# Experts in 25 slots of two 64-row halves instead of 32 slots of 128 rows, with a token table built from one-hot products

## The edit

A slot (now 25 of them) is a pair of 64-row halves, and each half belongs to one expert. The products of a slot are split into two: rows 0 to 63 with the weights of the upper half's expert where they were loaded, rows 64 to 127 with a copy of the lower half's expert's weights, each into its own half of the PSUM partitions. The copies are made once per slot: w1 and w3 half by ScalarE and half by VectorE (2048 elements a partition each), w2 by GpSimd (2048 elements a partition). The copies lie in the room of the output projection's weights. The table of row numbers is made of 18 small products of one-hot matrices in PSUM; the scatters and the way through memory are gone. The loads of w1 and w3 wait for the hidden product, that of w2 for the output product. The diff, cut:

```diff
-SLOTS = (2 * N_TOK + NE * (P - 1)) // P
-
+HALF = P // 2
+HALVES = (2 * N_TOK + NE * (HALF - 1)) // HALF
+SLOTS = -(-HALVES // 2)
+FULL = N_TOK // HALF
 WB = 3
 YB = 4
 SW = SLOTS + 2
+HOT = 2 * TILES
...
+        low13 = wo[:, 0:4, :].rearrange("p k n -> p (k n)").rearrange("p (k n) -> p k n", n=2 * DE)
+        low2 = wo[:, 6:8, :]
...
                 def load_expert(e, free=None):
 
 
                     if free is not None:
-                        waits(sp, seen, (ps_out.sem, free + 1))
+                        waits(sp, seen, (ps_hid.sem, free + 2))
                     for k, w in enumerate(("moe_w1", "moe_w3")):
                         sp.dma_start(w13[:, bass.ds(e % WB * KD, KD), k * DE:(k + 1) * DE],
                                      t[w][0, bass.ds(e, 1), :, :].rearrange("o (k p) f -> p (o k) f", p=P)
-                                     ).then_inc(w_in.sem, 16)
+                                     ).then_inc(w13_in.sem, 16)
+                    if free is not None:
+                        waits(sp, seen, (ps_out.sem, free + 2))
                     sp.dma_start(w2[:, bass.ds(e % WB * (DE // P), DE // P), :],
                                  t["moe_w2"][0, bass.ds(e, 1), :, :].rearrange("o (k p) n -> p (o k) n", p=P)
-                                 ).then_inc(w_in.sem, 16)
+                                 ).then_inc(w2_in.sem, 16)
                     if free is not None:
-                        waits(sp, seen, (w_in.sem, w_in.at(e, 48)))
+                        waits(sp, seen, (w13_in.sem, w13_in.at(e, 32)), (w2_in.sem, w2_in.at(e, 16)))
...
-                sp.wait_ge(cleared, 3)
-                sp.dma_start(t["tok_at"].rearrange("(p s) o -> p (s o)", s=SW), zi[:, :]).then_inc(tab0, 16)
                 sp.wait_ge(rt_dve, SX_DONE)
-                sp.dma_start(t["slot_expert"][:, :], sxi[0:1, :]).then_inc(sx_out, 16)
-                sp.wait_ge(scat, 16 * 2 * TILES)
-                sp.dma_start(tok[:, :], t["tok_at"].rearrange("(p s) o -> p (s o)", s=SW)).then_inc(tok_in, 16)
-                sp.wait_ge(sx_out, 16)
-                w_in.wait(sp, WB)
+                w13_in.wait(sp, WB)
+                w2_in.wait(sp, WB)
                 with sp.Fori(WB, NE) as e:
-                    load_expert(e, sp.value_load(t["slot_expert"][0:1, bass.ds(e + (SW - WB), 1)],
-                                                 min_val=0, max_val=SLOTS))
+                    load_expert(e, sp.value_load(sxi[0:1, bass.ds(e + (2 * SLOTS - WB), 1)], min_val=0,
+                                                 max_val=2 * SLOTS))
...
-                pe.matmul(hid[0][:, 0:N * NE], tri[:, :], A[:, :, :].rearrange("p n e -> p (n e)"),
-                          start=True, stop=True)
-                pe.matmul(hid[0][:, 256:256 + N * NE], ones[:, :], A[:, :, :].rearrange("p n e -> p (n e)"),
-                          start=True, stop=True).then_inc(rt_pe, 1)
+                pe.matmul(hid[0][:, 0:(N + 1) * NE], tri[:, :], A[:, :, :].rearrange("p n e -> p (n e)"),
+                          start=True, stop=False)
+                for n in range(N):
+                    last = pe.matmul(hid[0][:, (n + 1) * NE:(N + 1) * NE].rearrange("p (n e) -> p n e", e=NE), ones[:, :],
+                                     A[:, n:n + 1, :].to_broadcast([P, N - n, NE]), start=False, stop=n == N - 1)
+                last.then_inc(rt_pe, 1)
+                for c in range(HOT):
+                    T = P if c % N < PT else N_DEC
+                    if c % 3 == 0:
+                        pe.wait_ge(rt_dve, HOT_DONE + c // 3)
+                    last = pe.matmul(hTp[:, 0:SLOTS], hot[0:T, c, :], named[0:T, c, :], start=c == 0, stop=c == HOT - 1)
+                last.then_inc(rt_pe, 1)
                 pe.wait_ge(rt_dve, SX_DONE)
...
                 def hidden_rows(j, s, e):
                     a_xT.wait(pe, j, 1)
                     d_xT.wait(pe, j, 1)
-                    w_in.wait(pe, e, 48)
+                    w13_in.wait(pe, e, 32)
+                    pe.wait_ge(a_w13, j + 1)
+                    pe.wait_ge(d_w13, j + 1)
                     for k in range(KD):
-                        last = pe.matmul(hid[s][:, :], xT[:, k, :], w13[:, bass.ds(e % WB * KD + k, 1), :].rearrange(
-                            "p o n -> p (o n)"), start=k == 0, stop=k == KD - 1)
-                    last.then_inc(ps_hid.sem, 1)
+                        first, last = k == 0, k == KD - 1
+                        pe.matmul(hid[s][0:HALF, :], xT[:, k, 0:HALF], w13[:, bass.ds(e % WB * KD + k, 1), :].rearrange(
+                            "p o n -> p (o n)"), start=first, stop=last)
+                        done = pe.matmul(hid[s][HALF:P, :], xT[:, k, HALF:P], low13[:, k, :], start=first, stop=last)
+                    done.then_inc(ps_hid.sem, 2)
...
+                    w2_in.wait(pe, e, 16)
+                    pe.wait_ge(p_w2, j + 1)
                     for lo in (0, 512):
                         for k in range(DE // P):
-                            last = pe.matmul(acc[:, lo:lo + 512], hT[:, k, :],
-                                             w2[:, bass.ds(e % WB * (DE // P) + k, 1), lo:lo + 512].rearrange(
-                                                 "p o n -> p (o n)"), start=k == 0, stop=k == DE // P - 1)
-                    last.then_inc(ps_out.sem, 1)
-
-                expert = lambda j: pe.value_load(sxi[0:1, bass.ds(j, 1)], min_val=0, max_val=NE - 1)
+                            first, last = k == 0, k == DE // P - 1
+                            pe.matmul(acc[0:HALF, lo:lo + 512], hT[:, k, 0:HALF],
+                                      w2[:, bass.ds(e % WB * (DE // P) + k, 1), lo:lo + 512].rearrange(
+                                          "p o n -> p (o n)"), start=first, stop=last)
+                            done = pe.matmul(acc[HALF:P, lo:lo + 512], hT[:, k, HALF:P], low2[:, k, lo:lo + 512],
+                                             start=first, stop=last)
+                    done.then_inc(ps_out.sem, 2)
...
+                def low_hidden(j):
+                    e = low(j)
+                    w13_in.wait(act, e, 32)
+                    act.activation(low13[:, 0:KD // 2, :], w13[:, bass.ds(e % WB * KD, KD // 2), :],
+                                   ACT.Copy).then_inc(a_w13, 1)
+
                 def slot(j, s, fill):
                     exponential(j, s)
                     hidden_transposed(j - 1)
+                    low_hidden(j + 1)
                     transposed(j + 1)
                     output(j - 1, 1 - s, fill)
...
-                pool.wait_ge(rt_dve, AT_DONE)
-                pool.wait_ge(tab0, 16)
-                for n in range(2 * TILES):
-                    T = P if n % TILES < PT else N_DEC
-                    pool.indirect_dma_start(t["tok_at"][:, :], bass.IndirectOffsetOnAxis(at[0:T, n:n + 1], 0),
-                                            tid[0:T, n % TILES:n % TILES + 1], None).then_inc(scat, 16)
-                pool.wait_ge(tok_in, 16)
+                pool.wait_ge(rt_dve, TOK_DONE)
...
+                def low_output(j):
+                    ps_out.wait(pool, j)
+                    e = pool.value_load(sxi[0:1, bass.ds(j * 2 + 1, 1)], min_val=0, max_val=NE - 1)
+                    w2_in.wait(pool, e, 16)
+                    pool.tensor_copy(low2, w2[:, bass.ds(e % WB * (DE // P), DE // P), :]).then_inc(p_w2, 1)
+
                 for s in range(2):
                     gather(slice(s, s + 1), 0, s, False)
-                with pool.Fori(0, NS) as i:
-                    for s in range(2):
-                        gather(bass.ds(i * 2 + (2 + s), 1), i, s, True)
+                w2_in.wait(pool, WB)
+                gather(slice(2, 3), 0, 0, True)
+                with pool.Fori(0, NS - 1) as i:
+                    low_output(i * 2)
+                    gather(bass.ds(i * 2 + 3, 1), i, 1, True)
+                    low_output(i * 2 + 1)
+                    gather(bass.ds(i * 2 + 4, 1), i + 1, 0, True)
+                for j in range(2 * NS - 2, SLOTS):
+                    low_output(j)
...
+                step(dve.scalar_tensor_tensor(out=posm[:, :, :], in0=first[:, :].unsqueeze(1).to_broadcast([P, N, NE]),
+                                              scalar=float(HALF), in1=hid[0][:, 0:N * NE].rearrange("p (n e) -> p n e", e=NE),
+                                              op0=ALU.mult, op1=ALU.add))
+                step(dve.tensor_tensor(both[:, :, :, :], O[:, :, :, :],
+                                       posm[:, :, :].unsqueeze(1).to_broadcast([P, 2, N, NE]), ALU.mult))
+                step(dve.tensor_reduce(posf[:, :], both[:, :, :, :].rearrange("p k n e -> p (k n) e"), AX.X, ALU.add))
+
+                BR = [P, HOT, SLOTS + 1]
+                step(dve.tensor_tensor(reach, posf[:, :].unsqueeze(2).to_broadcast(BR),
+                                       starts[:, :].unsqueeze(1).to_broadcast(BR), ALU.is_ge))
```

(128 more changed lines are left out.)

42 lines of the change are left out of this document (17 added, 25 removed).

## The computation

```python
def hier_moe(h, wg, bg, we, be, w1, w3, w2):
    t = h.reshape(-1, D_MODEL)
    g_logit = t @ wg + bg                                   # 4 groups
    g_idx = argmax(g_logit); g_w = softmax(g_logit)[g_idx]
    e_logit = (t @ we + be).reshape(-1, 4, 4)[g_idx]        # 4 experts of the group
    top_v, top_i = lax.top_k(e_logit, 2)
    w = g_w * softmax(top_v)
    eid = g_idx * 4 + top_i
    comb = sum(one_hot(eid, 16) * w)
    hid = silu(einsum('td,edf->tef', t, w1)) * einsum('td,edf->tef', t, w3)   # f = 256
    hid = hid * comb
    return einsum('tef,efd->td', hid, w2)                   # w1, w3: 1024x256, w2: 256x1024 per expert
```

## Where the time went without the edit

| what | value |
|---|---|
| time, median of 3 runs | 1899.33 us (1899.2 to 1900.75) |
| profiled execution: time, span | 1899.02 us, 1897.3 us |
| TensorE busy over the span | 1647.2 us (87%) |
| VectorE, ScalarE, GpSimd busy | 866.8, 495.4, 186.5 us |
| L2439, hidden product of a slot, 512 records | 232.5 us |
| L2456, output product of a slot, 256 records | 118.3 us |
| L2439, idle before it until an expert load | 13.9 us |
| a 128x512 copy out of PSUM: ScalarE L2533, VectorE L2811 | 597 ns, 691 ns |
| an addition on VectorE, 128x256, SBUF only (L2817) | 283 ns |
| hidden product of slot 0 starts, output product of slot 31 ends | 1453.05, 1847.93 us |

### Its profile

The page is one execution under the profiler, slowest core; times in us unless marked ns, Lnnn a source line. Parts: engine busy times, 40 slices in busy tenths (PEclk is TensorE's granted clock), DMA queues, the critical chain, the costliest instruction groups (busy, mean ns, idle before and its releaser), DMA issues. The chain is left out here.

```text
span 1897.3 us, 29700 instructions
## 1 busy us (share of the span) xinstructions
PE 1647.2 (87%) x10426; PEld 975.4 (51%) x10427; DVE 866.8 (46%) x2380; ACT 495.4 (26%) x1134; POOL 186.5 (10%) x260
## 2 busy tenths in 40 slices
PE   6999999999977789998988888799943898999990
PEld 3455555555555567774556555545521443444440
DVE  1446555656563235444775655433440332333334
ACT  1122211222213123325766555311100111111110
POOL 0011101111010002110000000000003000000003
PEclk9999999999989889996999999899966999999995
DMA  9210011101256745524644442123261678762227
GB/s 310 80 41 25 29 35 40 37 19 36 84 194 206 207 114 137 169 78 136 212 147 152 141 149 77 53 94 114 79 217 45 221 271 281 275 233 89 88 80 291
DMA packets 137697, 250.75 MB, mean 132 GB/s; under 512 B 23404, under 2 KB 105372, under 8 KB 137052
## 3 DMA queue, kind: packets, MB, share of 16 engines
q1 hardware_dynamic: 122828, 176.27, 29.0%
q0 software_dynamic: 10048, 56.12, 8.7%
q10 hardware_dynamic: 4704, 16.80, 2.2%
HBM read 204.27 MB, written 74.23 MB: 147 GB/s over the span
## 5 line engine op out<-in xcount | busy, mean ns | idle before, releaser
L410 PE MATMUL p_acc<-sa_room,p_hT 128*128 128x384 f32 (+2 forms) x1152 | 425.4, 524 | 12.4 <-DMA b_s<-in_state_b 5.8
L410 PEld LDWEIGHTS p_acc<-sa_room,p_hT 128*128 128x128 f32 x1152 | 218.4, 193 | 193.4 <-issue 105.0
L2439 PE MATMUL m_hid<-m_w,m_xT 128*128 x512 | 232.5, 608 | 16.3 <-DMA m_w<-in_moe_w 13.9
L2439 PEld LDWEIGHTS m_hid<-m_w,m_xT 128*128 128x128 f32 x512 | 99.2, 195 | 144.5 <-issue 144.5
L2811 DVE COPY m_xT<-m_tp 128x512 f32<-128x512 f32 x32 | 22.1, 691 | 278.2 <-PE m_tp L2431 278.2
L2383 PE MATMUL m_acc<-m_wo,m_catT 128*128 128x512 f32 (+1 forms) x288 | 135.1, 625 | 9.6 <-DVE m_st L2666 5.8
L1267 ACT ACTIVATE pa_p<-pa_p,pa_nb 128x64 f32<-128x64 f32 (+8 forms) x192 | 123.5, 644 | 37.8 <-DVE pa_nb L1302 36.6
L2456 PE MATMUL m_acc<-m_w,m_hT 128*128 x256 | 118.3, 605 | 2.4 <-ACT m_hT L2543 2.4
L1183 PE MATMUL pa_tp<-pa_ident,pa_p 128*128 128x128 f32 (+1 forms) x660 | 105.7, 290 | 10.5 <-ACT pa_pT L1256 6.9
L1256 ACT ACTIVATE pa_pT<-pa_tp 128x512 f32<-128x512 f32 (+2 forms) x144 | 74.4, 537 | 83.5 <-PE pa_tp L1183 83.1
L1183 PEld LDWEIGHTS pa_tp<-pa_ident,pa_p 128*128 128x128 f32 (+1 forms) x660 | 69.8, 141 | 49.5 <-issue 20.1
(11 more groups left out here) (374 smaller groups left out, 2211.7 us busy)
## 6 DMA issues: line engine op xcount, KB each, us to landing
m_w<-in_moe_w SPq DMA_DIRECT2D x48, 1024.0 KB, 10.1
sa_room<-in_cache_a SPq DMA_DIRECT2D x16, 1536.0 KB
out_a_s<-in_cache_a POOLq DMA_DIRECT2D x8, 3048.0 KB
sc_x<-in_cache_c SPq DMA_DIRECT2D x64, 256.0 KB, 4.2
tmp_ys<-m_cat ACTq DMA_DIRECT2D x16, 512.0 KB, 3.3
tmp_ys<-m_x ACTq DMA_DIRECT2D x16, 512.0 KB, 3.2
sa_room<-in_w_in SPq DMA_DIRECT2D x3, 2048.0 KB, 18.8
sa_room<-in_w_in SPq DMA_DIRECT2D x4, 1536.0 KB, 12.7
```

The source lines that it names most:

```text
L410: last = pe.matmul(bank(i, c)[:, 0:cw], hT[i % 2][:, k, :], w[c][:, k, :], start=k == 0, stop=k == KD - 1)
L2439: last = pe.matmul(hid[s][:, :], xT[:, k, :], w13[:, bass.ds(e % WB * KD + k, 1), :].rearrange("p o n -> p (o n)"), start=k == 0, stop=k = ...
```

## Measured

Run time went down by 4.5%.

The changed kernel took 1811.47 us (median of 4 runs, 1810.69 to 1817.96) against 1899.26 us for the kernel before on the same chip: a ratio of 0.955, 95% interval 0.9522 to 0.9578, so 88 us or 4.5% faster.

| stretch | before | after | gain |
|---|---|---|---|
| start of the span to the first hidden product | 1453.05 us | 1436.54 us | 16.5 us |
| expert stage: first hidden product to the start of the last copy out of PSUM | 394.9 us | 324.1 us | 70.8 us |
| the rest: gather, sum and store of the rows | 49.3 us | 49.2 us | 0.1 us |

What follows compares the result with a forecast made beforehand. The prediction took TensorE to set the pace where the change acts. Its terms: 1899 - 81 (slots) - 21 (table) + 5 (copies) + 5 (load stalls) = 1807 us, stated as 1811 us for possible copy collisions, range 1788 to 1848.

Steps and rivals of the forecast that it cites:

- Seven slots less are worth 81 us: Expert stage on TensorE: seven slots go at 11.55 us each, if a slot costs what it did, saving 81 us.
- Two products with 64 stationary columns, in different column halves, take what one full product took: Expert stage on TensorE: with 512 columns, a pair of half products was expected to take one full product's time.
- The forecast's strongest way to lose: Expert stage: halves do not overlap at 512 columns, a slot takes 22.3 us, the kernel about 2066 us; slower: chance 0.06.
- The table's new chain takes 13 to 15 us, so about 21 us go: Counts to the first gather's row numbers: 36.5 us before, some 24 short VectorE steps at 13 to 15 us after.
- The copies cost 0.2 us a slot: Expert stage: ScalarE's and VectorE's weight copies just fit before the next hidden product; 0.2 us a slot allowed, 5 us.
- Tighter loads cost 5 us more: Expert weight loads: 14.3 us an expert, one-slot experts now use up to one pair; 5 us more stalls allowed.
- the forecast's 10 us of losses: Expert stage: the allowances of 5 us for the weight copies and 5 us for more load stalls.
- the 4 us that the forecast had added for collisions: Expert stage: because the weight copies could collide with each other, the forecast said 1811 us instead of 1807 us.

## Looking back

### Why the prediction was right, and which of its steps missed

The main cause of the outcome: TensorE sets the pace of the expert slots, each cost it 11.55 us before, and the change works off seven fewer while the two 64-row halves of a slot run side by side in the two column halves. Cutting six empty slots from the kernel before, and nothing else, took 69.6 us off its expert stage (first hidden product to the start of the last copy out of PSUM), 11.6 us a slot; taking the halves of the changed kernel apart in the queue lengthened a slot from 11.76 to 17.03 us and the kernel to 1929.15 us (one run).

The time was forecast as 1811 us and was 1811.47 us, but that exactness is luck. The steps:

- *Seven slots less are worth 81 us.* Right. It is seven times 11.55 us, and the kernel before with 26 slots instead of 32 confirms the price with 11.6 us a slot.
- *Two products with 64 stationary columns, in different column halves, take what one full product took.* Right, at 512 columns too: halves start 0.01 us apart, and pairs follow each other after 0.43 us. The forecast's strongest way to lose, halves one after the other, was real as a price: one record after the other in the same columns cost 0.43 us each.
- *The table's new chain takes 13 to 15 us, so about 21 us go.* The chain was sized nearly right: from VectorE's first step behind the counts to the first gather's row numbers 36.5 us became 15.3 us, 21.2 us less (36.5 less 13 to 15 us is 21.5 to 23.5, which the forecast rounded down). But the first hidden product came only 16.5 us earlier (18.3 us in a kernel that had only the new table), since the term left out what TensorE does ahead of this chain. The counts take 20 records instead of 4, and VectorE's first step behind them starts 4.2 us after the first product, where it was 1.4 us: 2.7 us. Another 0.7 us lie between the row numbers and the first hidden product, and 1.3 us ahead of the counts, where the profiled kernels differ by up to 6.5 us with almost the same work. Inside the chain VectorE's own steps took 12.5 us, and the rest is mostly a wait for the 18 one-hot products: they take 8.24 us at a granted clock of 0.50, behind idle times of 6.4 and 6.75 us (1 is 2.4 GHz), and end 2.4 us after VectorE's last preparing step.
- *The copies cost 0.2 us a slot.* The size was right, 11.76 against 11.55 us, the reason wrong. With each copy cut to one column the slot still took 11.78 us. The 0.2 us stand where TensorE goes from products with 64 columns to the transposes with 128 and back: hidden product to transposes 6.97 us instead of 6.87, transposes to output product 1.00 to 1.09 us instead of 0.91. The Trainium skill, TensorEngine Tiling (Array Packing), Key Properties, says that a change of the tiling mode drains TensorE; the trace agrees, with some 0.1 us at each seam. The copies themselves took 1.91 us (ScalarE), 1.23 us (VectorE) and 1.89 us (GpSimd); the forecast had about 2 us and 1.2 to 2.3 us for the first two, where no row gives its 1.2. What the copies do cost, at most 8.4 us of the stage, lies in the first slot, in the last, and behind late loads.
- *Tighter loads cost 5 us more.* The net was not there, since a gain was missing from the step: TensorE waited 13.9 us for loads before and 13.5 us in the changed kernel. SyncE now reads the slot at which a buffer comes free from on-chip memory instead of from DRAM, between two loads. With the slots of the kernel before and the new table this was worth 7.0 us of the stage (387.6 us against 394.6 us with the list written to memory and read from there), and TensorE waited 8.1 us for loads. Against these 8.1 us the new slots brought 5.4 us more of waiting, about what the step had. What loads still cost the changed kernel in all is 20 us: with w2 loads of an eighth its stage fell from 324.1 to 304.1 us.

The stage in one sum: 394.9 - 80.9 (slots) + 5.3 (25 slots at 0.21 more) - 7.0 (quicker read, if it is worth the same here) = 312.3 us; 324.1 were measured. Of the 11.8 us more, the run without copies gives up to 8.4 to the copies, and 3.4 or somewhat more remain that no run here takes apart. So the forecast's 10 us of losses were 17.1 us, less 7.0 us of a gain that it had not seen. The new table brought the first hidden product 4.5 us less than the forecast 21 us, and the 4 us that the forecast had added for collisions to its sum of 1807 us stood in for that: errors that cancel.

Left open: why a load takes longer in the changed kernel. Before, it landed 11.4 us after its first issue and the next was issued 3.0 us later; after, 14.0 and 1.45 us, with 270 GB/s instead of 293 on average over the tight stretch. Without the copies loads still came 15.1 us apart, against 15.6 with them. Loads were long without the halves too: with only the new table three in a row took 14.1, 11.3 and 13.1 us. Whether it is the gathers and stores, which may now fall inside the loads instead of between them, wasn't tried. Nor was the other half of the loads' change run by itself, that w1 and w3 wait for the hidden product and only w2 for the output product.

### What to carry to other kernels

Where TensorE works off padded blocks, count the blocks of the worst case, not those of the data: halving the block cut 32 slots to 25, and this paid here because two half-height products alternate in the queue between the two column halves. The operands for the second half may cost copies on three other engines and still be free in the steady state, if each ends before TensorE comes back to it; the price is then paid at the first and last block and wherever something else already made TensorE wait. When a change bundles several steps, run each alone: the quicker read between loads would have stayed unseen here behind a sum that came out right.

### What the runs showed of the hardware

- Products left the queue ahead of others that stand before them, where their column half was free. With all products of the upper half queued ahead of those of the lower, the first lower record started at 1666.65 us, ahead of the last three upper ones (1667.07, 1667.50, 1667.93), and four records overlapped at each border. So a slot took 17.03 us, and not the 22.1 us of records that never overlap. The Trainium skill, TensorE: Matmul & The Clock Gate, Step-by-step: what each phase is for, says that matmuls stay in program order and only weight loads are pulled ahead; by the recorded starts of this run that does not hold between column halves.
- VectorE's and GpSimd's copies within SBUF held each other up. In the changed kernel a weight copy of GpSimd took 1.89 us by itself and 2.80 us when it began 0.18 us after VectorE's; VectorE's next addition, 0.28 us otherwise, took 1.98 us and ended with GpSimd's copy:

```profile
1547.48 1.23 DVE L2877 COPY m_wo<-m_w 128x2048 f32 x1 [3.64 <-DMA m_w<-in_moe_w]
1547.66 2.80 POOL L2650 COPY m_wo<-m_w 128x2048 f32 x1 [10.46 <-PE m_acc L2482]
1548.63 1.98 DVE L2863 TENSOR_SCALAR m_hs<-m_hs 128x256 f32<-128x256 f32 x1
```

  That is the changed kernel's timeline behind a late load. The Trainium skill, SBUF — State Buffer, SBUF: two separate sides, calls the port pair of the two engines an exclusive lock and not a split bandwidth; the trace agrees, each waits for the other's whole instruction. In a steady slot they do not meet (VectorE 1679.04, GpSimd 1682.46 us), and it costs nothing.
- With the register read from DRAM on SyncE's queue, 3.0 us pass from the landing of one load to the issue of the next, with the read from on-chip memory 1.45 us (kernel before and changed kernel).
- Two waits of TensorE, of 2.7 us (until 1755.28 us) and 3.5 us (until 1581.49 us), were followed by three or four slow records, 0.83 to 0.84 us, at a granted clock of 0.54 (1755.28 to 1759 us) and 0.50 (1581.49 to 1584.3 us), about the lower of its two levels (1.2 GHz), before it was back at 0.42 us (2.4 GHz). Not every wait did that: behind 2.3 us (until 1534.69 us) and 2.8 us (until 1449.82 us) the first record took 0.64 us and the next ones 0.42 us, at a granted clock of 1.00.
